# Hybrid SSD and attention step on one core: part of the attention stage's preparation done in the later tiles of the state-space stage

## The edit

- The distance table is no longer a TensorE product. Two rows of position constants are loaded to all partitions (two tables of 128 x 2048), and VectorE adds them and the own position in tile 12 of the state-space loop; ScalarE takes the absolute value in tile 13. The small mask is filled by VectorE in tile 11. The attention stage then subtracts the distance from the mask.
- The SyncE stream issues these loads, the first two queries and the first 512 keys and values after the store of tile 10 (`load_ahead`), 9 loads in all, into memory that no longer overlaps with the state-space stage's.
- In the last tile VectorE does the skip and gate of the upper 512 columns, GpSimd those of the lower 512.
- The state-space block no longer waits for the last store and the store of the final state; two semaphores that both stages see take these waits into the attention stage (SyncE before the next keys, VectorE before the first row maximum).
- The logarithm and the exponential of the row factors run on ScalarE at the start of the sample's part of the tail.

```diff
@@ stage_ssd, sync
+                def load_ahead():
+                    sp.wait_ge(l_st, 16 * 6)
+                    sp.dma_start(b.dist[:, :], b.ins["c_pos"][0].partition_broadcast(P)).then_inc(t_in, 16)
+                    sp.dma_start(b.dist_low[:, :], b.ins["c_pos"][1].partition_broadcast(P)).then_inc(t_in, 16)
+                    sp.dma_start(b.own_pos[:, :], b.ins["c_slope"][2, 0, 0, :].unsqueeze(1)).then_inc(t_in, 16)
+                    for i, raw in ((0, b.qraw[:]), (1, b.qraw_1)):
+                        sp.dma_start(raw, b.featT[12 + 4 * i:16 + 4 * i, :, 0:P].rearrange("h p c -> p h c")
+                                     ).then_inc(pre_in, 16)
+                    for i in range(2):
+                        sp.dma_start(b.kv0[:, i, :], b.featT[20 + i, :, 0:512]).then_inc(pre_in, 16)
+                    for i in range(2):
+                        sp.dma_start(b.kv0[:, 2 + i, :].rearrange("p (t c) -> p t c", t=2),
+                                     b.v_p[2 * i * P:(2 * i + 2) * P, :].rearrange("(t p) c -> p t c", p=P)
+                                     ).then_inc(pre_in, 16)
...
-                    sp.dma_start(b.y_ssd[own(p), :], g[:, p % 2, :]).then_inc(ys_st[p % 2], 16)
+                    if p == NTL - 1:
+                        sp.wait_ge(g_late, 2)
+                    sp.dma_start(b.y_ssd[own(p), :], g[:, p % 2, :]
+                                 ).then_inc(ys_st[p % 2] if p < NTL - 1 else b.y_last, 16)
...
+                    if p == PRE:
+                        load_ahead()
                 sp.wait_ge(fin_out, 1)
                 sp.dma_start(b.ssm_p.rearrange("b (q r) p n -> (r p) (b q) n", r=2),
-                             fin.rearrange("p (q n) -> p q n", n=NS)).then_inc(out_st, 16)
-                sp.wait_ge(out_st, 16 * 9)
-                sp.wait_ge(l_st, 16 * 6)
-                sp.wait_ge(ys_st[0], 16 * 9)
+                             fin.rearrange("p (q n) -> p q n", n=NS)).then_inc(b.fin_st, 16)
+                sp.wait_ge(out_st, 16 * 8)
+                sp.wait_ge(pre_in, 16 * 6)
+                sp.wait_ge(ys_st[0], 16 * 8)
                 sp.wait_ge(ys_st[1], 16 * 8)
@@ stage_ssd, scalar
+                    if p == PRE + 3:
+                        act.wait_ge(dist_sum, 3)
+                        ac(b.dist[:, :], b.dist[:, :], ACT.Abs)
                 squares(NTL - 1)
-                act.wait_ge(norm, 2 * NTL)
-                ac(b.rstd[:], b.rstd[:], ACT.Ln, scale=2.0 / DS, bias=b.eps[:, :]).then_inc(norm, 1)
-                act.wait_ge(norm, 2 * NTL + 1)
-                ac(b.rstd[:], b.rstd[:], ACT.Exp, scale=-0.5).then_inc(norm, 1)
@@ stage_ssd, vector
                     if p + 2 < NTL:
                         cums(p + 2)
+                    if p == PRE + 1:
+                        v.memset(b.mask01[:], 0.0).then_inc(dist_sum, 1)
+                        dve.wait_ge(dist_sum, 1)
+                        for t in range(SEL0):
+                            e = t * P + keys_of(t)
+                            v.memset(b.mask01[0:CHUNK, e - CHUNK:e], -BIG)
+                        dve.wait_ge(t_in, 48)
+                        v.tensor_scalar(b.own_pos[:, :], b.own_pos[:, :], 1.0 / SLOPES[0], None, ALU.mult
+                                        ).then_inc(dist_sum, 1)
+                    if p == PRE + 2:
+                        dve.wait_ge(dist_sum, 2)
+                        v.scalar_tensor_tensor(b.dist[:, :], b.dist[:, :], b.own_pos[:, :], b.dist_low[:, :],
+                                               ALU.add, ALU.add).then_inc(dist_sum, 1)
+                    if p == NTL - 1:
+                        high = slice(512, DS)
+                        dve.wait_ge(sk_ready, p + 1)
+                        dve.wait_ge(y_used, p + 1)
+                        v.tensor_tensor(g[:, s, high], g[:, s, high], skip[:, s, high], ALU.add).then_inc(g_late, 1)
+                        dve.wait_ge(g_late, 1)
+                        dve.wait_ge(zs_in[s], 16 * (p // 2 + 1))
+                        v.tensor_tensor(g[:, s, high], g[:, s, high], zs[:, s, high], ALU.mult).then_inc(g_late, 1)
@@ stage_ssd, gpsimd
-                    gp.tensor_tensor(g[:, p % 2, :], g[:, p % 2, :], zs[:, p % 2, :], ALU.mult).then_inc(g_ready, 1)
+                    gp.tensor_tensor(g[:, p % 2, own_cols], g[:, p % 2, own_cols], zs[:, p % 2, own_cols], ALU.mult
+                                     ).then_inc(g_ready, 1)
@@ stage_tail, sync
-                load_kv(0)
-                sp.dma_start(lg[0:3, 4, 0:SEQ], b.ins["c_pos"]).then_inc(c_in, 16)
-                sp.dma_start(lg[0:3, 5, 0:P], b.ins["c_slope"][:, 0, 0, :]).then_inc(c_in, 16)
-                sp.dma_start(lg[:, 5, P:2 * P], b.ins["c_near"][:, 0, :]).then_inc(c_in, 16)
...
-                load_q(0)
-                load_q(1)
+                load_gate(0)
                 load_mask(2)
                 load_mask(3)
+                load_q(2)
+                load_gate(1)
+                sp.wait_ge(b.fin_st, 16)
+                sp.wait_ge(b.y_last, 16)
                 load_kv(1)
-                load_gate(0)
-                load_gate(1)
-                load_q(2)
                 load_kv(2)
@@ stage_tail, gpsimd
-                    nc.gpsimd.tensor_tensor(bias[:, t % 2, 0:L], ndist[:, SEQ - L:], m01, ALU.add).then_inc(biased, 1)
+                    nc.gpsimd.tensor_tensor(bias[:, t % 2, 0:L], m01, dist[:, SEQ - L:], ALU.subtract
+                                            ).then_inc(biased, 1)
...
                 parts(0)
-                pool.wait_ge(low_mask, 2)
-                pool.wait_ge(d_out, 1)
                 make_bias(0)
+                parts(1)
                 make_bias(1)
-                parts(1)
@@ stage_tail, tensor
-                pe.wait_ge(c_cast, 4)
-                for e in range(4):
-                    last = mm(PS[:, e, :], half[:, :], pos[:, e * 512:(e + 1) * 512], start=True, stop=(e < 3))
-                last = mm(PS[:, 3, 512 - P:], identb[:, :], near[:, :], start=False, stop=True)
-                last.then_inc(d_ready, 1)
-                pe.wait_ge(d_out, 1)
@@ stage_tail, scalar, before the sample's first keys
+                nc.scalar.activation(b.rstd[:], b.rstd[:], ACT.Ln, scale=2.0 / DS, bias=b.eps[:, :]
+                                     ).then_inc(row_factor, 1)
+                act.wait_ge(row_factor, 1)
+                nc.scalar.activation(b.rstd[:], b.rstd[:], ACT.Exp, scale=-0.5).then_inc(row_factor, 1)
                 keys_high(0)
@@ stage_tail, vector
-                v.memset(pos[:], 0.0)
...
-                v.tensor_scalar(ndist[:, :], PS[:, 0:4, :].rearrange("p a c -> p (a c)"), 1.0 / SLOPES[0], None,
-                                ALU.mult).then_inc(d_out, 1)
...
                     dve.wait_ge(biased, t + 1)
+                    if hc == 0:
+                        dve.wait_ge(b.fin_st, 16)
+                        dve.wait_ge(b.y_last, 16)
...
+                    if s == 4:
+                        dve.wait_ge(row_factor, 2)
```

More of the change, by code:

```diff
@@ L1072, in stage_ssd @@
         fin = seg[:, (NTL - 2) % 2, 0].rearrange("p h c -> p (h c)")
+        PRE = 10
         x = sb("x", [P, 3, DS])
@@ L1101, in stage_ssd @@
         dS_ready, dS_exp = sem("dS_ready"), sem("dS_exp")
+        t_in, pre_in, dist_sum, g_late = sem("t_in"), sem("pre_in"), sem("dist_sum"), sem("g_late")
         new_ready, new_done = sem("new_ready"), sem("new_done")
@@ L1334, in squares @@
                     for gr in range(2):
+                        if p == NTL - 1 and gr == 1:
+                            act.wait_ge(g_late, 2)
                         wait(act, norm, 2 * p + gr)
@@ L1525, in _ @@
                     pool.wait_ge(y_used, p + 1)
-                    gp.tensor_tensor(g[:, p % 2, :], g[:, p % 2, :], skip[:, p % 2, :], ALU.add).then_inc(y_skip, 1)
+                    own_cols = slice(0, DS if p < NTL - 1 else 512)
+                    gp.tensor_tensor(g[:, p % 2, own_cols], g[:, p % 2, own_cols], skip[:, p % 2, own_cols], ALU.add
+                                     ).then_inc(y_skip, 1)
                     pool.wait_ge(y_skip, p + 1)
                     pool.wait_ge(zs_in[p % 2], 16 * (p // 2 + 1))
-                    gp.tensor_tensor(g[:, p % 2, :], g[:, p % 2, :], zs[:, p % 2, :], ALU.mult).then_inc(g_ready, 1)
+                    gp.tensor_tensor(g[:, p % 2, own_cols], g[:, p % 2, own_cols], zs[:, p % 2, own_cols], ALU.mult
+                                     ).then_inc(g_ready, 1)
 def stage_tail(nc, b):
@@ L1547, in stage_tail @@
         GH = AH // KVG
-        qraw = m("qraw", [P, GH, P])
+        qraw = b.qraw
         qp = [m("qh", [P, 2, GH, P], F32R), m("ql", [P, 2, GH, P], F32R)]
@@ L1551, in stage_tail @@
         oT = m("oT", [P, 512])
[L1552 to L1557, removed]
+        assert m.end <= b.ahead_at
+        bias, dist, mask, mask01 = b.bias, b.dist, b.mask, b.mask01
+        m = b.map("attend_small", b.ahead_end)
```

(43 more changed lines are left out.)

## The program it belongs to

```python
# state-space branch
y = y + d_skip.astype(F32)[:, None] * xs
g = y.reshape(B, L, D_SSM) * jax.nn.silu(z.astype(F32))
g = g.reshape(B, L, N_SSD_GROUPS, D_SSM // N_SSD_GROUPS)
g = g * lax.rsqrt(jnp.mean(g * g, axis=-1, keepdims=True) + RMS_EPS)
...
# attention branch
dist = jnp.abs(qpos[None, :, None] - top_idx).astype(F32)
slopes = alibi_slopes().reshape(N_KV_HEADS, N_ATT_HEADS // N_KV_HEADS)
logits = logits - slopes[None, None, :, :, None] * dist[:, :, None, None, :]
p = jax.nn.softmax(logits, axis=-1)
out = jnp.einsum('bqgrk,bqkgd->bqgrd', p, v_g)
```

## The kernel as it stood

| what | value |
|---|---|
| median of 3 runs | 2685.41 us (2685.21 to 2686.3) |
| the profiled execution's own time | 2681.43 us |
| its span in the trace | 2679.6 us |
| TensorE busy | 2501.3 us (93%) |
| VectorE, ScalarE, GpSimd busy | 1911.4, 1411.7, 773.1 us |
| mean granted TensorE clock | 0.984 |

### Its profile

The page is one execution under the profiler, slowest core; times in us unless marked ns, Lnnn a source line. Parts: engine busy times, 40 slices in busy tenths (PEclk is TensorE's granted clock), DMA queues, the critical chain, the costliest instruction groups (busy, mean ns, idle before and its releaser), DMA issues. The chain is left out here.

```text
span 2679.6 us, 39677 instructions
## 1 busy us (share of the span) xinstructions
PE 2501.3 (93%) x14786; PEld 2173.0 (81%) x14787; DVE 1911.4 (71%) x3236; ACT 1411.7 (53%) x2559; POOL 773.1 (29%) x779
## 2 busy tenths in 40 slices
PE   7998979999999999998989967999999987999997
PEld 6887779999999888998966745777787777888886
DVE  3799888988998899538758856777776667444443
ACT  3678657677777661224356655655555555222221
POOL 0011324334343333435437763322121131000000
PEclk9999989999999999999999979999999999999998
DMA  7330063232234433367544543221110047422210
GB/s 244 120 100 4 1 215 101 89 95 86 88 93 150 145 99 95 95 211 222 183 141 157 166 159 99 85 59 49 43 44 24 21 145 243 165 87 95 95 63 24
DMA packets 187512, 294.70 MB, mean 110 GB/s; under 512 B 29482, under 2 KB 131765, under 8 KB 185782
## 3 DMA queue, kind: packets, MB, share of 16 engines
q1 hardware_dynamic: 164521, 220.30, 26.2%
q0 software_dynamic: 22800, 71.88, 7.5%
HBM read 181.92 MB, written 110.20 MB: 109 GB/s over the span
## 5 line engine op out<-in xcount | busy, mean ns | idle before, releaser
L825 PE MATMUL PS<-project_wh,project_xh 128*128 128x256 f32 x1224 | 347.0, 284 | 0.2 <-ACT project_st L882 0.2
L825 PE MATMUL PS<-project_wh,project_xl 128*128 128x256 f32 x1224 | 346.4, 283 | 0.0
L825 PE MATMUL PS<-project_wl,project_xh 128*128 128x256 f32 x1224 | 346.4, 283 | 0.0
L2346 DVE TENSOR_TENSOR attend_ptl<-PS,attend_pth 128x512 fp32r<-128x512 f32 x272 | 185.3, 688 | 167.7 <-ACT attend_pth L2204 167.2
L825 PE MATMUL PS<-project_xh,project_wh 128*128 128x384 f32 (+1 forms) x848 | 302.7, 357 | 1.8 <-DMA project_xl<-x_parts 1.8
L825 PE MATMUL PS<-project_xl,project_wh 128*128 128x384 f32 (+1 forms) x848 | 302.6, 357 | 0.0
L825 PE MATMUL PS<-project_xh,project_wl 128*128 128x384 f32 (+1 forms) x848 | 302.6, 357 | 0.0
L937 DVE TENSOR_SCALAR_CACHE_REDUCE spare_spare<-all_S,project_cand 128x768 bf16<-128x768 f32 (+8 forms) x288 | 291.6, 1036 | 0.0
L2204 ACT CAST attend_pth<-PS 128x512 fp32r<-128x512 f32 x272 | 156.7, 583 | 149.4 <-PE PS L2019 145.1
L825 PEld LDWEIGHTS PS<-project_wh,project_xh 128*128 128x128 f32 x1224 | 234.9, 192 | 0.5 <-ACT project_st L882 0.5
L825 PEld LDWEIGHTS PS<-project_wl,project_xh 128*128 128x128 f32 x1224 | 234.9, 192 | 0.0
(11 more groups left out here) (343 smaller groups left out, 6117.2 us busy)
## 6 DMA issues: line engine op xcount, KB each, us to landing
project_raw<-in_w_in SPq DMA_DIRECT2D x80, 512.0 KB, 3.9
featT<-project_st POOLq DMA_DIRECT2D x66, 192.0 KB, 2.5
all_S<-featT SPq DMA_DIRECT2D x12, 1024.0 KB, 5.9
featT<-project_st POOLq DMA_DIRECT2D x44, 256.0 KB, 2.3
x_parts<-index_s_x POOLq DMA_DIRECT2D x10, 1024.0 KB, 7.3
gate_s<-project_st POOLq DMA_DIRECT2D x68, 128.0 KB, 2.2
gate_a<-project_st POOLq DMA_DIRECT2D x68, 128.0 KB, 2.4
ssd_x<-x_tok SPq DMA_DIRECT2D x17, 512.0 KB, 5.0
```

Source lines behind the costliest of these rows:

```text
L825: last = nc.tensor.matmul(PS[:, r % 8, 0:w], lhsT, rhs, start=(k == 0 and j == 0), stop=(k == KT - 1 and j == 2))
L2346: v.tensor_tensor(pt[1][:, c % 3].rearrange("p h c -> p (h c)"), PS[:, PT_BANK[c % 3], :], pt[0][:, c % 3].rearrange("p h c -> p (h c)"), ...
```

## Expected

No engine is full at the boundary; a chain of dependent steps leaves TensorE idle 21.3 us. Terms -16.0 + 2.6 + 2.0 = -11.4 us gave 2674.0 us, between 2669.0 and 2679.0 us.

## On the chip

Run time stayed within half a per cent, up by 0.17%.

The changed kernel took 2689.65 us (median of 14 runs, 2684.88 to 2693.9) against 2685.28 us before (median of 14 runs): ratio 1.0017, 95% interval 1.0009 to 1.0025. It is slower by some 4 us where 11 us less were forecast, and lies above the forecast range (2669.0 to 2679.0 us). The profiled execution took 2689.14 us, its span is 2687.3 us.

A forecast was written before the change was run, and what follows sets the result against it.

The forecast's parts named there:

- the sample's part: ScalarE, ahead of the sample's first keys: the moved 3.2 us reappear and delay the last attention tile's gating; 2.6 us lost.
- the boundary: Last state-space transposes to first logits: logarithm, exponential, load latency and distance table leave the chain; logits near 1582.7 us, 16.0 saved.
- the late tiles: State-space tiles 11 and 12: 3.7 MB of loads, a VectorE wait and a 2 to 3 us table addition; 2.0 us lost.
- the mean slack of VectorE: Late state-space tiles: VectorE has 13 us of slack in 80 us, under 2 us a tile, so 2.0 us counted.
- the landing: Late tiles: the 2.1 MB of tables take some 7 to 12 us to load, and VectorE waits for them in tile 11.
- the parts of the keys: After the state-space block's end near 1580.0 us: 1.1 us of casts and 1.5 us of subtractions, then first logits.

The follow-up runs named there:

- a third record: Kernel before with only the row factors' logarithm and exponential moved to the start of the sample's part; 2691.59 us against 2685.03, ratio 1.0022.

## Afterwards

### Why the prediction was wrong

The forecast was 16.0 us saved at the boundary (between the last tiles of the state-space stage and the first logits of attention), 2.6 lost in the sample's part, where the row factors' logarithm and exponential went, and 2.0 lost in the late tiles, where the distance table went: 11.4 us less in sum. The kernel became 4.4 us slower (ratio 1.0017, 1.0009 to 1.0025).

1. **The late tiles: the mis-sized term, and the main cause of the outcome.** The prediction priced the table work at 2.0 us by taking the mean slack of VectorE. The six tiles between the stores of tiles 9 and 15 took 72.06 us instead of 62.09, 10.0 us more, which takes back most of the 12.3 us that the boundary gave. With the same loads but without the wait for them and the passes over the tables, the tiles took 62.20 us and the kernel was faster than before (ratio 0.9965, 0.9952 to 0.9978). So it is not that the loads crowd out the tiles' own.
   - The wait: VectorE stood 4.60 us for three loads, about 2 of them for the 0.5 KB of own positions alone, and TensorE, idle behind it, ran the next 32 matmuls in 5.53 us instead of 3.74. The prediction had the landing (7 to 12 us; it was 8.3 and 8.2 for the tables and 9.7 for the own positions) and the wait, but let slack absorb it. With the loads issued one tile earlier the wait was gone, and the tiles took 68.41 us: 3.7 us less.
   - The passes: the mean idle time of VectorE was no room for them, because other engines waited at the place where they stood. The addition of 2.64 us stood on VectorE ahead of the next tile's work, TensorE waited 1.64 us behind it, and GpSimd's multiplication beside it took 4.29 us instead of 2.36. The absolute value, which the prediction left out, took 1.90 us on ScalarE ahead of the exponentials: that tile's interval was 12.7 us instead of 10.35. With the loads one tile earlier, 2.3 us of excess were left around the addition and 2.4 at the absolute value; the other 1.7 came where GpSimd waited for a gate load that was issued after the moved loads.
2. **The boundary: right in kind, too large (16.0 us forecast, 11.3 measured from the store of tile 15 to the first logits, 12.3 to the first attention result).** The state-space block ended about where the forecast put it (9.7 us after the store of tile 15; 8.9 was forecast), but the first logits came 6.6 us after the next block's start, not 2.7. The forecast counted the parts of the keys alone and put GpSimd at nothing: it spent 4.5 us clearing the finished stage's 59 semaphores one by one and then 1.9 us making the query parts. In the kernel before, such clears were hidden, since GpSimd waited for its queries until 1591.51 us, some 7 us after its block's start. With the clears moved to SyncE the first logits came 3.1 us after the start; the first attention result came only 1.5 us earlier, since that block itself began 1.2 us later.
3. **The sample's part: right in kind, 2.6 us forecast, 3.2 us on ScalarE and 3.9 to 5.4 us from the thirty-first attention result to the first output.** The six records with the factors moved took 141.98 to 145.34 us there, the two without 138.40 and 139.91, so the forecast size is not refuted. Moved alone, the logarithm and exponential made the kernel before slower (ratio 1.0022, 1.0013 to 1.0032): at the block's end they had run beside stores that ended as late, so that moving them gained 0.02 us there. ScalarE's two function table loads are 1.28 us each here; the Trainium skill, "ScalarE: Activation LUTs", section "What ACT_TABLE_LOAD costs", gives about 1.28 us for the load itself and about 2.66 us for a switch with the drain that belongs to it. The trace agrees with the first figure and not with the second: the first load starts 0.02 us after the work before it and the activation 0.02 us after the load.
4. **Early attention** (first to seventh result) took 1.7 to 4.0 us more than in two records of the kernel before, a stretch that the forecast put at nothing. Its granted clock varies between records of one kernel (1.00 and 0.83 in the same 20 us), and a third record with this code as before took only 1.1 us less than the changed kernel, so this part is not settled.

With the loads one tile earlier and the clears on SyncE, the change is a little faster than the kernel before (2680.72 against 2686.36 us, ratio 0.9984, 0.9975 to 0.9994), which agrees with points 1 and 2.

### What to carry to other kernels

Work moved out of a gap into a loop is paid at the place in the chain where it is put: look for the engine whose next instruction the following engine waits for, not for mean slack, and do not let an in-order engine wait there for a fresh load. When a gap's longest waits are removed, ask what each engine does in the gap besides; here semaphore clears, which no row of the profile names, came last. Where one wait stands for several loads, look at which lands last: here it was the smallest. A step at the end of a stage is free while something beside it ends later, and costs its full length where it is moved ahead of a dependent chain.

### What the runs showed of the hardware

- Clearing semaphores one by one took GpSimd about 76 ns each (4.49 us for 59) and SyncE about 57 ns (3.39 us); in the changed kernel's profile GpSimd's time for it is part of 7.95 us of idle time with the releaser "issue".
- A GpSimd multiplication that started during VectorE's 128x2048 addition took 4.29 us: it ended 2.22 us after the addition did, and alone it takes 2.36, so it stood almost still beside it. The Trainium skill, "SBUF — State Buffer", section "SBUF: two separate sides", says that a VectorE instruction with two inputs in SBUF and a GpSimd instruction that reads SBUF take a shared pair of ports in turn, each for its whole length; the trace agrees. The addition waited as well: it began 0.49 us before GpSimd's instruction of that time ended and took 2.64 us, and with the loads one tile earlier it began 1.06 us before and took 3.21, which leaves 2.15 us in both.
- After 4.81 us without work TensorE ran one tile's matmuls at about two thirds of their pace (5.53 us for 3.74). Its granted clock was 0.50, the lower of its two levels (1.2 of 2.4 GHz), from 1535 to 1540 us, and 1.00 again from 1545 us on; in the late tiles before the change it was 1.00.
